# Delta rule and gated branch: receptance, value, first gate, query and key products in three rounded passes, low parts by GpSimd

### Which function is being tuned?

```
def second_block(x, c, positions, ...):
    for l in range(DEPTH):                          # 2 layers
        ...
        h = _rms_norm(x, norm_pre[l]) * (1 + scale[:, None, :]) + shift[:, None, :]
        p = h @ w_in[l]
        (m_cq, m_ckv, m_kr, m_z, r_streams, r_z,
         g_q, g_k, g_v, g_l, g_z, gate_a, gate_b, gate_c) = _split(p, IN_SIZES)
        o_mla = _mla_branch(m_cq, m_ckv, m_kr, m_z, ...)
        o_rwkv = _rwkv7_branch(r_streams, r_z, ...)
        o_gla = _gla_branch(g_q, g_k, g_v, g_l, g_z, ...)
        merged = (jax.nn.sigmoid(gate_a) * o_mla + jax.nn.sigmoid(gate_b) * o_rwkv
                  + jax.nn.sigmoid(gate_c) * o_gla)
        y = merged @ w_out[l]
        x = x + gate[:, None, :] * _rms_norm(y, norm_post[l])
    return x

def _rwkv7_branch(streams, z, mu, ...):
    prev = jnp.pad(streams, ((0, 0), (1, 0), (0, 0)))[:, :-1]
    streams = streams + mu * (prev - streams)
    r, k, v, w_l, a_l = _split(streams, (RWKV_WIDTH, RWKV_WIDTH, RWKV_WIDTH, ...))
    ...                                             # decays, normed keys, the recurrence over tokens, group norm, bonus
    return (y * jax.nn.silu(z)) @ w_o
```

### Which lines change?

Five jobs of each layer, 28 units (receptance `r`, value `v`, the first gate units `gb0`, the gated branch's `gq` and `gk`), become three-pass jobs of a new kind, "shared": ScalarE casts the high part, GpSimd subtracts the low part (`low_g`). VectorE's own subtractions go on for the other jobs. `r`, `v` and `gb0` get three high buffers of their own (`KEY_HIGHS`), and `AA` and `CC` move elsewhere. The value's first part before the head sums is five units, not four. The split of the layer input for the gated branch (`HX`) is made earlier: ScalarE's cast ahead of the last `rz` bank, VectorE's subtraction at the end of the chunk tiles instead of in the merge of `ro`. ScalarE's casts are spread among its other steps.

```diff
         KAI = buf(8)
         assert place[0] <= AR
         place[0] = after_preparation
+        KEY_HIGHS = [rounded(UNIT, at=aligned() + n * UNIT) for n in range(HIGHS)]
         R_HIGH = rounded(DK, T)
         place[0] = tile_base
         SQT, _, RST = (buf(DK, T) for _ in range(3))
 
         place[0] = lent
-        AA, SW, CC = (buf(DK, T) for _ in range(3))
+        SW = buf(DK, T)
+        assert place[0] <= lent + HIGHS * UNIT
+        AA, CC = KKDD, V_
         place[0] = lent
         BDT, KDT, VTK, KKT = ([buf(D), None] for _ in range(4))
         after_tokens = place[0]
...
-        unit_high, unit_high_s, unit_low = sem("unit_high_by_vector"), sem("unit_high_by_scalar"), sem("unit_low")
+        unit_high, unit_high_s = sem("unit_high_by_vector"), sem("unit_high_by_scalar")
+        unit_low, unit_low_g = sem("unit_low_by_vector"), sem("unit_low_by_gpsimd")
         unit_used = sem("unit_used")
         layer_high, layer_split, layer_high_again = sem("layer_input_high"), sem("layer_input_split"), sem("layer_input_high_again")
         layer_raw, bonus_sums = sem("layer_input_raw"), sem("bonus_sums")
...
 
+        def wait_parts_pe(u):
+
+            low = unit_low_g if job_of[u].high == "shared" else unit_low
+            pe.wait_ge(low.sem, low_at[u] + 1)
+
         def first_units_by_pieces(job, ready, n):
 
             s, rounds = job.at % 2, job.at // 2
             for i in range(2):
-                pe.wait_ge(unit_low.sem, split_at[job.first + i] + 1)
+                wait_parts_pe(job.first + i)
             if rounds:
...
             if job.high:
-                pe.wait_ge(unit_low.sem, split_at[u] + 1)
+                wait_parts_pe(u)
                 w = high_view(job, u), raw_view(job, u, UNIT_LOW)
                 passes = ((0, 0), (0, 1), (1, 0))
             else:
...
                     high_parts(dve, dve.tensor_copy, u, unit_high)
-                dve.wait_ge(done.sem, done.due(dve))
+                dve.wait_ge(done.sem, high_at[u] + 1)
                 raw = raw_view(job_of[u], u, UNIT_RAW)
                 dve.tensor_tensor(raw_view(job_of[u], u, UNIT_LOW), raw, high_view(job_of[u], u).bitcast(F32), ALU.subtract)\
                    .then_inc(unit_low.sem, 1)
+
+        def low_g(jobs):
+
+            for u in (u for j in jobs for u in range(j.first, j.first + j.units)):
+                gp.wait_ge(unit_high_s.sem, high_at[u] + 1)
+                raw = raw_view(job_of[u], u, UNIT_RAW)
+                gp.tensor_tensor(raw_view(job_of[u], u, UNIT_LOW), raw, high_view(job_of[u], u).bitcast(F32), ALU.subtract)\
+                  .then_inc(unit_low_g.sem, 1)
 
         def take_units(eng, job, step, before=None, only=None):
 
...
-                return Stream(n, 2 * n, HX if high else H, columns(w, IN_AT[name] + at * COLS), high=high)
+            def proj(name, n, high=None, at=0, highs=None):
+                return Stream(n, 2 * n, HX if high else H, columns(w, IN_AT[name] + at * COLS), high=high, highs=highs)
...
                 "mo": merge("mla_w_o_2", OM),
-                "k": proj("k", 4, "vector"), "r": proj("r", 4), "v": proj("v", 4),
-                "gb0": proj("gb", 2), "gb1": proj("gb", 1, at=2), "gb2": proj("gb", 1, at=3),
+                "k": proj("k", 4, "vector"), "r": proj("r", 4, "shared", highs=KEY_HIGHS), "v": proj("v", 4, "shared", highs=KEY_HIGHS),
+                "gb0": proj("gb", 2, "shared", highs=KEY_HIGHS), "gb1": proj("gb", 1, at=2), "gb2": proj("gb", 1, at=3),
                 "rz0": proj("rz", 2), "rz1": proj("rz", 1, at=2), "rz2": proj("rz", 1, at=3),
-                "gq": proj("gq", 2), "gk": proj("gk", 2),
+                "gq": proj("gq", 2, "shared"), "gk": proj("gk", 2, "shared"),
                 "ro": merge("rwkv_w_o_2", (R_HIGH, R_LOW), "scalar"),
                 "gv": Stream(4, 8, HX, gv_loads, kt=4, width=COLS, high="vector", by_token=True),
                 "gz": proj("gz", 4, "vector"), "gc": proj("gc", 4, "scalar"),
...
             job_of += [j] * j.units
         split_units = [u for u, j in enumerate(job_of) if j.high]
         split_at = {u: i for i, u in enumerate(split_units)}
-        split_left = [list(split_units)]
+        by_gpsimd = [u for u in split_units if job_of[u].high == "shared"]
+        by_vector = [u for u in split_units if job_of[u].high != "shared"]
+        low_at = {u: i for units in (by_gpsimd, by_vector) for i, u in enumerate(units)}
+        cast_by_vector = [u for u in split_units if job_of[u].high == "vector"]
+        cast_by_scalar = [u for u in split_units if job_of[u].high != "vector"]
+        high_at = {u: i for units in (cast_by_vector, cast_by_scalar) for i, u in enumerate(units)}
+        split_left = [list(by_vector)]
         last_split = [rec_zb.through(), att_v[1].through()]
-        high_by_act = [[u for u in split_units if job_of[u].high == "scalar"]]
+        high_by_act = [list(cast_by_scalar)]
 
 
         def native_pieces_pe(job, ks, ready):
...
                 pe.matmul(bank[:, T:], flat(W2)[:, D + k * P:D + k * P + P], WL[:, 1:], start=True, stop=True).then_inc(done, 1)
             multiply_units(j["r"])
             head_sums_pe(SQR, DK, vbanks)
-            multiply_units(j["v"], range(4))
+            multiply_units(j["v"], range(5))
             head_sums_pe(RK, DK, abanks)
-            multiply_units(j["v"], range(4, 8))
+            multiply_units(j["v"], range(5, 8))
             multiply_units(j["gb0"])
             pe.wait_ge(tile_operands.sem, tile_operands.due(pe))
             chunk_tiles_pe(j)
             head_sums_pe(R, DK, vbanks)
+            pe.wait_ge(layer_split.sem, layer_split.due(pe))
             multiply_units(j["gq"], range(2))
             head_sums_pe(SQT, DK, abanks)
             multiply_units(j["gq"], range(2, 4))
...
             multiply_units(j["ro"])
 
         def gla_pe(j):
-            pe.wait_ge(layer_split.sem, layer_split.due(pe))
             multiply_units(j["gv"])
             multiply_units(j["gz"], range(4))
             pe.wait_ge(taken[0].sem, halves(0, j["gv"]))
...
             state_update_v(2)
             state_values_v(1)
             tile_out_v(1)
+            dve.wait_ge(layer_high_again.sem, layer_high_again.due(dve))
+            dve.tensor_tensor(HX[1], H, HX[0].bitcast(F32), ALU.subtract)\
+               .then_inc(layer_split.sem, 1)
 
         def rwkv_v(j, l):
             n2 = lambda n: f"{n}_2/{l}"
...
-
-            def layer_low(i):
-                if i == 0:
-                    dve.wait_ge(layer_high_again.sem, layer_high_again.due(dve))
-                    dve.tensor_tensor(HX[1], H, HX[0].bitcast(F32), ALU.subtract)\
-                       .then_inc(layer_split.sem, 1)
-
-            merge_v(j["ro"], TMP, 3, layer_low)
+            merge_v(j["ro"], TMP, 3)
 
         def gate_in_v(j, l):
             n2 = lambda n: f"{n}_2/{l}"
...
             act.activation(WL[0:64, 1:], WL[0:64, 1:], ACT.Tanh)\
                .then_inc(lora_ready.sem, 1)
             act.wait_ge(lora_ready.sem, lora_ready.due(act))
-            take_units(act, j["k"], keep(raw[0], ACT.Copy, 1))
+            take_units(act, j["k"], keep(raw[0], ACT.Copy, 1), only=range(3))
+            high_act(j["r"].first)
+            take_units(act, j["k"], keep(raw[0], ACT.Copy, 1), only=range(3, 4))
+            high_act(j["r"].first + 2)
             for k in range(DK):
                 bank, full, free = abanks.empty()
                 act.wait_ge(full.sem, full.due(act))
...
                    .then_inc(free.sem, 1)
                 act.wait_ge(free.sem, free.due(act))
             act.nop().then_inc(lora_gates.sem, 1)
-            take_units(act, j["r"], keep(raw[1], ACT.Copy, 1))
+            take_units(act, j["r"], keep(raw[1], ACT.Copy, 1), high_before(j["r"], 2))
             logarithms_act()
+            high_act(j["v"].first + 2)
             act.wait_ge(cumulated.sem, cumulated.due(act))
             act.activation(flat(E1), flat(CC), ACT.Exp, scale=-KAPPA)\
                .then_inc(scalar_step.sem, 1)
...
             act.activation(flat(E2), flat(CC), ACT.Exp, scale=KAPPA)\
                .then_inc(scalar_step.sem, 1)
             act.wait_ge(scalar_step.sem, scalar_step.due(act))
+            high_act(j["v"].first + 3)
             act.activation(flat(SW), flat(SW), ACT.Exp, scale=-KAPPA)\
                .then_inc(decays.sem, 1)
             act.wait_ge(decays.sem, decays.due(act))
+            take_units(act, j["v"], keep(raw[2], ACT.Copy, 1), only=range(1))
+            high_act(j["v"].first + 4)
             act.wait_ge(guarded_squares.sem, guarded_squares.due(act))
             act.activation(flat(SQR), flat(SQR), ACT.Ln)\
                .then_inc(scalar_step.sem, 1)
             act.wait_ge(scalar_step.sem, scalar_step.due(act))
+            high_act(j["v"].first + 5)
             act.activation(flat(SQR), flat(SQR), ACT.Exp, scale=-0.5)\
                .then_inc(head_rms.sem, 1)
```

(27 more changed lines are left out.)

### Where does the old version spend its time?

One profiled execution on the slowest core, in us unless ns is written; L12 is line 12 of the kernel. 1 busy time (PEld: TensorE's weight loads), 2 busy tenths in 40 slices (PEclk: granted clock), 3 DMA queues, 4 the chain that ended last, 5 costly groups with the idle time before them and its releaser, 6 DMA issues.

```text
span 2013.0 us, 41616 instructions
## 1 busy us (share of the span) xinstructions
PE 1929.2 (96%) x18047; PEld 1783.3 (89%) x18047; DVE 1328.2 (66%) x1722; ACT 713.8 (35%) x1023; POOL 97.7 (5%) x137
## 2 busy tenths in 40 slices
PE   8999999999899999999999999997999998999998
PEld 8988999998599999989887879996998887888997
DVE  7896687747657866864675339676764676428765
ACT  5573433435533331240423123243222234204243
POOL 2000000100400000020000000001002000000000
PEclk9999999999999998999999999998999999999999
DMA  8555478853347794645440236454653540135643
GB/s 216 140 144 157 149 236 266 266 147 116 99 148 258 253 258 106 166 117 154 118 116 6 74 102 173 122 161 104 170 160 102 148 128 22 45 99 147 164 121 111
DMA packets 473063, 291.41 MB, mean 145 GB/s; under 512 B 26679, under 2 KB 467484, under 8 KB 472776
## 3 DMA queue, kind: packets, MB, share of 16 engines
q1 hardware_dynamic: 466688, 262.20, 46.7%
q0 software_dynamic: 5312, 25.32, 3.3%
q10 hardware_dynamic: 904, 1.58, 0.3%
HBM read 288.02 MB, written 1.05 MB: 144 GB/s over the span
## 4 chain that ended last, share of the span: by engine, by line
PE 82%; DVE 13%; ACT 3%; issue 2%; POOL 0%; DMA 0%; DVEq 0%; ACTq 0%; POOLq 0%
PE bank L705 38%; PE bank L1422 6%; PE bank L1424 6%; PE bank L1423 6%; PE bank L694 4%; PE bank L664 2%; DVE rounded L730 2%; PE bank L901 2%; PE bank L893 2%; PE bank L1625 1%; PE bank L1612 1%; PE bank L1068 1%; PE bank L787 1%; PE bank L1474 1%; PE bank L1593 1%
## 5 line engine op out<-in xcount | busy, mean ns | idle before, releaser
L705 PE MATMUL bank<-rounded 128*128 128x256 f32 (+1 forms) x4584 | 564.2, 284 | 12.0 <-DVE rounded L730 9.4
L705 PEld LDWEIGHTS bank<-rounded 128*128 128x128 f32 (+1 forms) x4584 | 550.6, 189 | 21.2 <-DVE rounded L730 14.6
L730 DVE TENSOR_TENSOR rounded<-arena,rounded 128x1024 fp32r<-128x1024 f32 (+1 forms) x251 | 303.4, 1214 | 86.6 <-ACT rounded L719 80.5
L1422 PE MATMUL bank<-parts 128*128 128x256 f32 x1024 | 290.5, 284 | 1.0 <-DVE parts L2226 1.0
L1424 PE MATMUL bank<-parts 128*128 128x256 f32 x1024 | 289.8, 283 | 0.0
L1423 PE MATMUL bank<-parts 128*128 128x256 f32 x1024 | 289.8, 283 | 0.0
L705 PE MATMUL bank<-common,arena 128*128 128x256 f32 x1280 | 285.4, 380 | 0.0
L705 PEld LDWEIGHTS bank<-common,arena 128*128 128x128 f32 x1280 | 240.1, 189 | 39.8 <-issue 4.8
L770 ACT ACTIVATE arena<-bank 128x512 f32<-128x512 f32 x114 | 67.6, 597 | 436.1 <-PE bank L705 423.1
L1422 PEld LDWEIGHTS bank<-parts 128*128 128x128 f32 x1024 | 196.5, 192 | 1.5 <-issue 1.3
L1423 PEld LDWEIGHTS bank<-parts 128*128 128x128 f32 x1024 | 196.6, 192 | 0.1
(11 more groups left out here) (391 smaller groups left out, 2497.9 us busy)
## 6 DMA issues: line engine op xcount, KB each, us to landing
arena<-in_w_in SPq DMA_DIRECT2D x190, 512.0 KB, 3.8
whole<-in_ffn_w_gate_up SPq DMA_DIRECT2D x44, 1024.0 KB, 5.2
arena<-in_ada_w POOLq DMA_DIRECT2D x32, 768.0 KB, 6.3
whole<-in_ffn_w_down SPq DMA_DIRECT2D x16, 1408.0 KB, 7.0
arena<-in_rec_w_in SPq DMA_DIRECT2D x36, 512.0 KB, 3.8
arena<-in_att_w_qkv SPq DMA_DIRECT2D x24, 512.0 KB, 3.7
arena<-in_rec_w_out SPq DMA_DIRECT2D x16, 512.0 KB, 3.7
arena<-in_mla_w_o SPq DMA_DIRECT2D x16, 512.0 KB, 3.8
```

The lines of the kernel that those rows point to most:

```text
L705: last = pe.matmul(psum[s][0:c, m % 2 * T:m % 2 * T + T], w[a][:, k, cols], x[b][:, k, :], start=(k, a, b) == (0, 0, 0), stop=k == job.kt ...
L730: dve.tensor_tensor(raw_view(job_of[u], u, UNIT_LOW), raw, high_view(job_of[u], u).bitcast(F32), ALU.subtract)\
L1422: pe.matmul(bank, w_hi, x_hi, start=start and k == 0, stop=False)
```

### How fast was the old version?

| | |
|---|---|
| time, median of 3 | 2012.38 us (2011.87 to 2013.97) |
| profiled execution | 2014.74 us, span 2013.0 us, granted TensorE clock 0.987 |
| TensorE (PE) busy | 1929.2 us, 96% |
| VectorE (DVE) busy | 1328.2 us, 66% |
| ScalarE (ACT) busy | 713.8 us, 35% |
| GpSimd (POOL) busy | 97.7 us, 5% |
| chain that ended last | PE 82%, DVE 13%, ACT 3% |
| ScalarE cast of a unit (L719), 128 x 1024 | 1056 ns, 120 of them |
| VectorE low part of a unit (L730) | 1214 ns, 251 of them |

### Faster or slower?

New time over old: 1.0318, so slower.

The changed kernel takes 2077.88 us (median of four runs, 2074.88 to 2078.91) against 2013.18 us: 64.7 us more, a ratio of 1.0318 with a 95% interval of 1.03 to 1.0336. The forecast was 1993 us.

| first layer, us | before | after |
|---|---|---|
| decay gates to the first tile matmul | 959.14 to 1043.60: 84.5 | 961.63 to 1064.82: 103.2 |
| chunk tiles, to the last `rz` units | 1043.60 to 1171.96: 128.4 | 1064.82 to 1196.43: 131.6 |
| from there to the gated value units | 1171.96 to 1239.34: 67.4 | 1196.43 to 1274.73: 78.3 |

A forecast was written before the change was run, and what follows sets the result against it. TensorE was taken to bound the kernel where the change acts. Per layer, 7 to 9 us (delta rule), 1.2 us (query) and 1.5 us (input split) made about 10 us, 20 us in all: 2013.18 to 1993 us, range 1984 to 2007.

The forecast's parts named there:

- TensorE sets the end, and each converted unit saves 0.59 us there: Where the change acts, TensorE bounds; 56 units in three rounded passes save 33 us on it, not all on the path.
- VectorE would just keep up: Delta rule: VectorE, mixing the value until about 1040.4, would still keep pace with the value's end some 7.5 us earlier.
- 7 to 9 us less: Gain counted per layer for receptance, value and first gate units, out of 11.7 us saved on TensorE.
- GpSimd is the weakest step: Low parts: 2.6 to 3.2 us per 1,024-column unit, as long as TensorE's 2.88 us; lateness becomes a stall.
- slower case: GpSimd needs 4.5 us a unit beside busy VectorE; layers lose about 9 us, regain 3; about 2024 us; slower 0.08.
- ScalarE's two casts ahead of the decay gates delay TensorE by about 2 us: Two receptance units are cast before the decay gates, 1.06 us each, set against the 11.7 us a layer.
- Query and key give about 1 us a layer and otherwise almost nothing: Gated branch: two query units ahead of the head sums give 1.2 us; the rest run beside VectorE's normalisation.
- 20 us in all: Total gain over both layers, about 10 us each: delta rule units, query units and 1.5 us from the earlier input split.

### Why was the prediction wrong?

The main cause: GpSimd's subtractions read SBUF, and while one runs, VectorE's two-operand instructions on SBUF stand still (some with one operand too), on the very chain that the end waits for. With 20 such subtractions a layer added to the kernel before, whose results nothing used, it took 2049.07 us in place of 2015.95 us. With the changed kernel's subtractions replaced by zero fills of about the same total length, which read nothing, it took 2007.5 us, not 2077.88 us.

- **TensorE sets the end, and each converted unit saves 0.59 us there.** The size held: eight units in three passes took 22.97 us in the changed kernel against 27.73 us, 0.60 us a unit. With fills and 40 units converted, TensorE's busy time fell by 24.9 us, 0.62 us a unit; in the changed kernel it fell by 10 us only, with a mean granted clock of 0.968 in place of 0.987. That TensorE would go on setting the end didn't hold: the chain's VectorE share rose from 13% to 22%.
- **VectorE would just keep up.** This is the step that failed. It took VectorE's preparation (mixing each stream with the token before it, the running sums of the decays, the operands of the chunk tiles) at its durations of before, with no room left over, and beside it put 20 instructions a layer on GpSimd at no cost to VectorE. In the first layer the eight decay sums took 20.33 us in place of 5.77, the 24 mixing steps of 128 x 256 24.55 us in place of 12.39, and four of the two-operand instructions of 128 x 2048 took 4.3 to 4.4 us in place of 2.29. TensorE stood still for VectorE for 19.9 us (10.18, 5.82 and 3.87), and the stretch from the decay gates to the chunk tiles took 103.2 us in place of 84.5. The forecast had 7 to 9 us less. With fills that read nothing VectorE did just keep up: TensorE had none of these waits, and the stretch took 74.7 us.
- **GpSimd is the weakest step, as a supplier of low parts.** The length was right (2.6 to 3.2 us forecast, 3.08 measured, 2.41 undisturbed), the danger was looked for in the wrong place. TensorE waited for GpSimd's subtractions for 15.2 us in both layers, for VectorE ahead of head sums and tiles for 40.0 us. The forecast's slower case, 2024 us, had GpSimd at 4.5 us a unit; the kernel came out far slower with GpSimd at 3.08 us.
- **ScalarE's two casts ahead of the decay gates delay TensorE by about 2 us.** TensorE waited 2.28 us there in place of 0.39. Right behind that wait, from 966.6 to 970.6 us, its granted clock was 0.57, near the lower of its two levels (1.2 GHz of 2.4), and the stretch of the gates took 10.95 us in place of 8.17.
- **Query and key give about 1 us a layer and otherwise almost nothing.** They cost: with them back in one pass the kernel took 2053.33 us, not 2077.88. GpSimd worked just while VectorE normalised the delta rule's output (scale and shift 9.33 us in place of 3.55), and with key units to cast first ScalarE made the first output casts behind the gate functions (3.46 us). Reads are only a part of this: with fills everywhere the two still cost 12.5 us (2007.5 against 1994.96).
- **20 us in all.** With query and key in one pass and GpSimd writing without reading, the kernel took 1994.96 us against 2016.74 us: 21.8 us. Without 1.2 us a layer for the query, the forecast leaves 17.6 us for this kernel, so the sum over TensorE was about right for the delta rule; the missing term there was the contention, 58.4 us (2053.33 - 1994.96, subtractions against fills). The 24.6 us that query and key cost came on top.

The Trainium skill has the rule on the page "SBUF — State Buffer", section "Who interferes with whom": a VectorE instruction with two inputs in SBUF contends with a GpSimd instruction that reads SBUF, not with one that only writes it, and the loser is blocked for the whole instruction. The traces agree on each point: a mean of 2.54 us a decay sum beside subtractions of 2.56 us, 0.72 us beside fills, 1.64 us beside subtractions cut in two. The same section says that `tensor_scalar`, copies and casts can enter modes that contend with GpSimd too; with fills alone eight one-operand `TENSOR_SCALAR` took 8.29 us in place of 2.68, which agrees.

What stays open: the chunk tiles (the matmuls that wait for VectorE's preparation) took 3.2 us longer a layer (131.6 against 128.4), and no run takes this apart fully. In the kernel before with the added subtractions, which leaves the tiles' own work as it was, they took 130.8 us. There and in the changed kernel TensorE stood still for VectorE just ahead of them (4.81 and 3.87 us), and its granted clock was 0.70 over their first 5.6 to 5.7 us, where it was 1.00 in the kernel before; in the changed kernel the first 32 matmuls of one kind took 1.80 us and the next 1.10 us. With fills and query and key in one pass the clock stayed at 1.00 there, and the tiles took 129.7 us, 1.4 us more than before for a cause that no run separates.

### What carries over to other kernels?

An idle engine isn't free help: before work goes to GpSimd, ask what VectorE runs at that moment, which operands of it lie in SBUF, and whether VectorE has slack on the path. Work that only writes is cheaper but not free: here it held up VectorE's one-operand instructions. Long chains of short VectorE instructions suffer most, since each can wait for a whole GpSimd instruction (the eight decay sums took 3.5 times as long, single long instructions 1.9 times); evictions from PSUM didn't suffer here. When the busy time of an engine rises with its instruction count unchanged, compare the durations of one instruction in both traces and lay the other engines' timelines beside it.

### What did the runs show of the hardware?

- Two-operand instructions of VectorE and subtractions of GpSimd, both on SBUF, went in turns and not side by side: beside seven subtractions seven running sums of 128 x 256 passed, 2.7 to 2.9 us each in place of 0.72. An eight-column instruction with one operand took 2.20 us in place of 0.17 and ended with GpSimd's subtraction, and GpSimd's own went from 2.41 us to 3.08 us on average.
- Cutting GpSimd's subtraction in two cut the mean of these sums from 2.54 to 1.64 us, but the long ones then held up GpSimd more often, and TensorE's waits for GpSimd rose from 15.2 to 26.2 us. The kernel took 2065.87 us in place of 2077.88: only about 12 of the 64.7 us came back.
- GpSimd's fill of 128 x 1024 took 0.97 us (972 ns a record), a subtraction of the same size 2.41 us undisturbed. Beside fills VectorE's two-operand instructions kept their times (decay sums 0.72 us), while one-operand ones were held up: eight `TENSOR_SCALAR` of 128 x 256 took 8.29 us in place of 2.68, a copy of 128 x 32 0.77 us in place of 0.19.
